# Residual rows kept in HBM during the expert loop, six high-part buffers instead of four, all weight pieces split

### What does this kernel compute?

```
h   = x + mixer(rmsnorm(x))
xt  = rmsnorm(h)
top 4 of 32 experts per token, gates = softmax(top values)
for each expert e, for the tokens that took it:
    gt  = min(xb @ w_gate[e] + b_gate[e], 7)
    up  = clip(xb @ w_up[e] + b_up[e], -7, 7)
    hdn = (up + 1) * (gt * sigmoid(1.702 * gt))
    y   = (hdn @ w_down[e] + b_down[e]) * gate
out = rmsnorm(h + sum of y over the 4 experts of a token)
```

### Which lines change?

The residual rows h are stored to a tensor `h_rows` in HBM as they become ready, and loaded back in one transfer ahead of the last expert's down pieces. h's place in SBUF holds two more high-part buffers, so the ring is six deep and the high parts go five pieces ahead; in the first eight pieces and in the last pass (`tail=True`) it stays at four buffers and three ahead. The plain float32 half of the gate piece is gone: all pieces are split whole. As h is back only late, row sums start later in the last pass: four stand in it and twelve behind it. VectorE's `hT_low_part` moves from i = 4 to i = 3 and `hidden_small` from i = DOWN + 3 to DOWN + 2 in the middle passes.

```diff
-HIGH_RING = 4
-AHEAD = HIGH_RING - 1
+HIGH_RING, TAIL_RING = 6, 4
+AHEAD, TAIL_AHEAD = HIGH_RING - 1, TAIL_RING - 1
-RAW = D_MODEL
...
+        h_rows = nc.dram_tensor("h_rows", [P, NQ, D_MODEL], F32, kind="Internal").ap()
...
-        w_high = over("w_high", ring_at, 0, [P, HIGH_RING, PIECE])
+        high_places = [(ring_at, s * PIECE) for s in range(TAIL_RING)] + [(h_at, s * PIECE) for s in range(HIGH_RING - TAIL_RING)]
+        w_high = [over(f"w_high{s}", *place, [P, PIECE]) for s, place in enumerate(high_places)]
+
+        def high_slot(i, tail=False):
+            return w_high[i % (TAIL_RING if tail else HIGH_RING)]
...
+        def split_at(i, first=False, last=False, before_last=False):
+            if first:
+                return {8: [11, 12], 9: [13, 14], 10: [15], 11: [16]}.get(i, [i + TAIL_AHEAD])
+            if last:
+                return [i + TAIL_AHEAD] if 0 < i and i + TAIL_AHEAD < PIECES + SPLIT_LAST else []
+            return [] if before_last and i == PIECES - 1 else [i + AHEAD]
... (SP, behind the zeroing of y_rows)
+            for n in range(NQ - 1):
+                sp.wait_ge(h_ready, 2 * n + 2)
+                sp.dma_start(h_rows[:, n, :], h[:, n, :]).then_inc(h_stored, 16)
             sp.wait_ge(wout_done, 2 * NQ)
             for i in range(3, 7):
                 load(i, 0)
+            sp.wait_ge(h_ready, 2 * NQ)
+            sp.dma_start(h_rows[:, NQ - 1, :], h[:, NQ - 1, :]).then_inc(h_stored, 16)
... (SP, behind the loop)
             final = expert_at(N_EXPERTS - 1)
+            sp.wait_ge(piece_used, TAIL - PIECES)
+            sp.dma_start(h[:, :, :], h_rows).then_inc(h_back, 16)
             for c, p in enumerate(LAST_DOWN):
... (ScalarE)
-            def high_part(i, b, at, raw=0):
+            def high_part(i, b, at, tail=False):
 
                 act.wait_ge(raw_piece[i], 16 * (b + 1))
-                if not (isinstance(at, int) and at < HIGH_RING):
-                    act.wait_ge(piece_used, at - AHEAD)
-                s.copy(w_high[:, i % HIGH_RING, raw:], w_raw[i][:, raw:]).then_inc(high_ready, 1)
+                if isinstance(at, int) and at == DOWN + TAIL_RING:
+                    act.wait_ge(h_stored, 16 * NQ)
+                if not (isinstance(at, int) and at < TAIL_RING):
+                    act.wait_ge(piece_used, at - (TAIL_AHEAD if tail else AHEAD))
+                s.copy(high_slot(i, tail)[:, :], w_raw[i][:, :]).then_inc(high_ready, 1)
... (act_odd; act_even, dve_odd and dve_even alike)
-                    if i + AHEAD < DOWN:
-                        high_part(i + AHEAD, j + 1, base + i + AHEAD)
-                    elif i + AHEAD < PIECES:
-                        high_part(i + AHEAD, j, base + i + AHEAD)
-                    else:
-                        high_part(i + AHEAD - PIECES, j + 2, base + i + AHEAD, RAW if i + AHEAD == PIECES else 0)
+                    for q in split_at(i, before_last=before_last):
+                        high_part(q % PIECES, j + (1 if q < DOWN else 0 if q < PIECES else 2), base + q)
... (dve_even)
-                    if i == 4:
+                    if i == (4 if first or last else 3):
                         hT_low_part(j)
...
                     if not last and i == DOWN + 2:
                         limit_up_small(j + 1, 3 * h + 2)
-                    if not last and i == DOWN + 3:
                         hidden_small(j + 1)
... (add_row)
                 if k:
                     dve.wait_ge(combined, k)
+                else:
+                    dve.wait_ge(h_back, 16)
...
-            ROW_AT = {0: 0, 4: 1, 6: 2, 7: 3, DOWN + 2: 4, DOWN + 3: 5}
+            ROW_AT = {6: 0, 7: 1, DOWN + 2: 2, DOWN + 3: 3}
...
-            for k in range(6, 11):
+            for k in range(4, 7):
                 add_row(k)
             late_low_part(1, pair[0])
-            for k in range(11, NJ):
+            for k in range(7, NJ):
                 add_row(k)
... (piece_small)
-                        if i == GATE and kk * D_MODEL < RAW:
-                            t.matmul(to[half], rows.bitcast(F32), w_raw[i][:, cols], start=(opens and kk == 0), stop=False)
-                            continue
-                        t.matmul(to[half], rows, w_high[:, i % HIGH_RING, cols], start=(opens and kk == 0), stop=False)
+                        t.matmul(to[half], rows, high_slot(i, tail)[:, cols], start=(opens and kk == 0), stop=False)
```

More of the change, by code:

```diff
@@ L1005, in act_even @@
                         hS_part(N_EXPERTS - 1, xS)
-                    if i + AHEAD < DOWN:
-                        high_part(i + AHEAD, j + 1, base + i + AHEAD)
-                    elif i + AHEAD < PIECES:
-                        high_part(i + AHEAD, j, base + i + AHEAD)
[L1011 to L1014, removed]
+                    for q in split_at(i, first=isinstance(j, int) and j == 0, last=last):
+                        if q < PIECES or not last:
+                            high_part(q % PIECES, j + (1 if q < DOWN else 0 if q < PIECES else 2), base + q, tail=last or (isinstance(base, int) and base + q == DOWN + TAIL_RING - 1))
+                        else:
+                            high_last(q - PIECES, base + q)
                     if i == 0 and not (isinstance(j, int) and j == 0):
@@ L1591, in dve_even @@
                 base = PIECES * j + 8
+                first = isinstance(j, int) and j == 0
                 for i in range(PIECES):
[L1594 to L1600 removed]
+                    for q in split_at(i, first=first, last=last):
+                        if q < PIECES or not last:
+                            low_part(q % PIECES, base + q, tail=last)
+                        else:
+                            low_last(q - PIECES, base + q)
+                    if i == (4 if first or last else 3):
                         hT_low_part(j)
@@ L2009, in transpose_h, with piece @@
                 last.then_inc(h_transposed, 1)
-            def piece(i, at, high, low, to, opens=False):
+            def piece(i, at, high, low, to, opens=False, tail=False):
                 pe.wait_ge(low_ready, at + 1)
@@ L2023, in piece, with piece_small @@
                 last.then_inc(piece_used, 1)
[L2025 removed]
+            def piece_small(i, at, both, to, opens=False, w=None, tail=False):
                 pe.wait_ge(low_ready, at + 1)
@@ L2079, in gate, with up @@
                         between()
-            def up(b, base, high=xT_high, low=xT_low, between=None, fold_gate=None, small=False):
+            def up(b, base, high=xT_high, low=xT_low, between=None, fold_gate=None, small=False, tail=False):
                 if not (isinstance(b, int) and b == 0):
@@ L2089, in up @@
                     if small:
-                        piece_small(UP + i, base + i, xS, U_TO, opens=(i == 0))
+                        piece_small(UP + i, base + i, xS, U_TO, opens=(i == 0), tail=tail)
                     else:
-                        piece(UP + i, base + i, high, low, U_TO)
+                        piece(UP + i, base + i, high, low, U_TO, tail=tail)
                     if i == 2 and fold_gate is not None:
@@ L2153, in _ @@
             turn_gates()
-            up(0, UP, high=x0T_high, low=x0T_low)
+            up(0, UP, high=x0T_high, low=x0T_low, tail=True)
             transpose_x(1)
@@ L2210, in _ @@
                     gate(b, split)
-                    up(b, split + UP)
+                    up(b, split + UP, tail=True)
                     transpose_h(b)
@@ L2214, in _ @@
                     transpose_x(b + 1)
-                    down(b, split + DOWN, unstored=2)
+                    down(b, split + DOWN, unstored=2, tail=True)
 _INS = ['x', 'g_mix', 'w_in', 'b_in', 'conv_w', 'conv_b', 'ln_g', 'ln_b', 'rpb', 'w_out', 'b_out', 'g_ffn',
```

65 lines of the change are left out of this document (29 added, 36 removed).

### What does the profiler show before the change?

How to read it: one execution, slowest core, us unless ns; L and a number is a source line. 1 busy time by engine, 2 the same in 40 slices (tenths; PEclk the granted TensorE clock), 3 DMA queues, 4 the chain that set the end, 5 groups by cost and what they waited for, 6 DMA issues and landing times.

```text
span 1317.7 us, 17627 instructions
## 1 busy us (share of the span) xinstructions
PE 1260.4 (96%) x5719; PEld 1003.1 (76%) x5719; DVE 1223.9 (93%) x1025; ACT 967.6 (73%) x788; POOL 318.1 (24%) x245
## 2 busy tenths in 40 slices
PE   4999989889999999999999999999999999999986
PEld 3887768767878778787778788787887878778763
DVE  6899966699999999999999999999999999999997
ACT  4241665358797979888888888887979797979861
POOL 6001000101131313141404132332322231313252
PEclk9999889989999999999999999999999999999998
DMA  8925791589999999999999999999999999999994
GB/s 281 388 84 144 273 365 37 199 326 405 392 422 399 424 408 414 412 413 421 412 401 411 421 409 422 409 421 410 421 411 422 411 422 409 422 409 412 416 392 145
DMA packets 89961, 481.60 MB, mean 365 GB/s; under 512 B 11017, under 2 KB 11316, under 8 KB 40774
## 3 DMA queue, kind: packets, MB, share of 16 engines
q1 hardware_dynamic: 77742, 448.89, 84.7%
q0 software_dynamic: 10400, 27.14, 6.1%
q10 hardware_dynamic: 1784, 5.14, 1.2%
HBM read 447.46 MB, written 41.66 MB: 371 GB/s over the span
## 4 chain that ended last, share of the span: by engine, by line
PE 79%; DVE 13%; issue 3%; ACT 2%; DMA 2%; POOL 0%; DVEq 0%; SPq 0%; ACTq 0%
PE pair L2020 13%; PE pair L2021 12%; PE pair L2022 12%; PE pair L2036 11%; PE pair L2037 11%; DVE area_m L1189 4%; DVE w_low L1340 3%; PE pair L2007 2%; PE pair L2034 2%; PE pair L2000 2%; PE pair L2043 2%; PE pair L2055 2%; DVE h L1695 1%; PE pair L1797 1%; PE pair L1798 1%
## 5 line engine op out<-in xcount | busy, mean ns | idle before, releaser
L1340 DVE TENSOR_TENSOR w_low<-w_raw,w_high 128x2048 fp32r<-128x2048 f32 x380 | 835.9, 2241 | 26.9 <-ACT w_high L884 24.8
L884 ACT CAST w_high<-w_raw 128x2048 fp32r<-128x2048 f32 x380 | 701.0, 1876 | 157.6 <-PE pair L2022 124.5
L2036 PE MATMUL pair<-w_high,xS 128*128 128x512 f32 x488 | 198.8, 407 | 0.4 <-DVE w_low L1574 0.3
L2020 PE MATMUL pair<-w_high,xT_high 128*128 128x512 f32 x480 | 192.2, 400 | 1.6 <-DVE w_low L1340 1.6
L2037 PE MATMUL pair<-w_low,xS 128*128 128x512 f32 x488 | 190.5, 390 | 0.0
L2021 PE MATMUL pair<-w_low,xT_high 128*128 128x512 f32 x480 | 187.9, 391 | 0.0
L2022 PE MATMUL pair<-w_high,xT_low 128*128 128x512 f32 x480 | 187.3, 390 | 0.0
L2020 PEld LDWEIGHTS pair<-w_high,xT_high 128*128 128x128 f32 x480 | 90.1, 188 | 31.0 <-issue 9.9
L663 POOL DMA_INDIRECT y_rows<-area_m,place_now x30 | 105.1, 3504 | 28.1 <-issue 28.1
L2036 PEld LDWEIGHTS pair<-w_high,xS 128*128 128x128 f32 x488 | 91.7, 188 | 24.2 <-issue 4.2
L2037 PEld LDWEIGHTS pair<-w_low,xS 128*128 128x128 f32 x488 | 91.7, 188 | 22.1 <-issue 3.8
(11 more groups left out here) (375 smaller groups left out, 1874.7 us busy)
## 6 DMA issues: line engine op xcount, KB each, us to landing
w_raw<-in_w_gate SPq DMA_DIRECT2D x128, 1024.0 KB, 10.1
w_raw<-in_w_up SPq DMA_DIRECT2D x128, 1024.0 KB, 11.7
w_raw<-in_w_down SPq DMA_DIRECT2D x128, 1024.0 KB, 11.0
y_rows<-area_a SPq DMA_DIRECT2D x1, 15360.0 KB, 53.4
ring<-in_w_in SPq DMA_DIRECT2D x5, 2048.0 KB, 18.9
y_rows<-area_t SPq DMA_DIRECT2D x1, 9216.0 KB, 30.9
ring<-in_w_out SPq DMA_DIRECT2D x2, 2048.0 KB, 7.9
h<-in_x SPq DMA_DIRECT2D x4, 512.0 KB, 9.4
```

Of the source, the lines that this page charges most:

```text
L884: s.copy(w_high[:, i % HIGH_RING, raw:], w_raw[i][:, raw:]).then_inc(high_ready, 1)
L1340: v.tensor_tensor(w_low[i][:, raw:], w_raw[i][:, raw:], w_high[:, i % HIGH_RING, raw:].bitcast(F32), ALU.subtract).then_inc(low_ready, 1)
L2020: t.matmul(to[half], tok_high, hi, start=(opens and kk == 0), stop=False)
L2036: t.matmul(to[half], rows, w_high[:, i % HIGH_RING, cols], start=(opens and kk == 0), stop=False)
```

### How long did it take before?

| what | us |
|---|---|
| median of 3 runs | 1319.36 (1318.9 to 1319.72) |
| the profiled execution, its own time | 1319.38 |
| its span | 1317.7 |
| PE busy | 1260.4 (96%) |
| PEld busy (weight loads of PE, beside it) | 1003.1 (76%) |
| DVE (VectorE) busy | 1223.9 (93%) |
| ACT (ScalarE) busy | 967.6 (73%) |
| POOL (GpSimd) busy | 318.1 (24%) |
| bytes moved by DMA | 481.60 MB, mean 365 GB/s |

### What was predicted before the run?

PE was taken to bound the loop, with transfers at most 4 us behind at its end, then DVE. 0 for the loop + 4.7 + 5.5 = 10.2 us on 1319.38 gave 1329.6 us, range 1325 to 1334 (chance 0.63).

### Did it help?

Slower: a run takes 0.75% more time than it did.

The changed kernel takes 1329.51 us (median of 5 runs, 1329.0 to 1332.68) against 1319.36 us for the kernel before (median of 5, 1318.29 to 1322.89); the ratio is 1.0075, 95% interval 1.0054 to 1.0097. The forecast was 1329.6 us. The profiled execution took 1329.0 us with a span of 1327.2 us, 9.5 us over the span before. Lines of the kernel have moved: the casts stand at L907, the low parts at L1356, the row sums at L1712, and the two sums that close the tail at L1752.

The account below looks back on a forecast made before the run.

Parts of the forecast that it names:

- What bounds the kernel: Whole kernel: PE bounds the loop, transfers at most 4 us behind at its end, then DVE; transfers need 63 to 64 us a pair.
- No more raw gate piece: Gate pieces of 16 experts: PE saves 0.81 us each, 13.0 us in all; PE pair 61.9 us, DVE 61.7 us.
- Nothing makes the transfers faster: Loop's end: bytes stay, PE falls to the pace of landings; only 2.6 to 4.1 us of 13.0 us could be had.
- Its signs: Late loop: landing times stop growing at 18 to 20 us; PE idles 1 to 2 us a pair in the last third.
- Six high buffers, five ahead: Loop: PE has nothing to be smoothed in the middle, zero gain; ScalarE's earlier wait for landings also costed at zero.
- Residual rows out: Four 0.5 MB stores on SP's queue: nothing waits for them; bounds 0 to 1.2 us, taken as 0.
- Residual rows back and the new wait: Loop's end: 2.10 MB load behind p11 takes 6.0 us, lands at 1273.7; first row sum and tail move 6.1 us later.
- Rows moved to the tail: Tail: second late low part begins 4.7 us later; four more rows behind it cost 5.5 us.
- A: Rival, chance 0.11 (with D): transfers are no limit, all 13.0 us come through; 8.9 us faster, 1310.5 us.
- B: Rival, chance 0.13: transfers bind, but h is back in time for its first row sum; +1.5 us, 1320.9 us.
- C: Rival, chance 0.13: ScalarE's deeper lead makes fold copies wait for landings, PE runs 5.2 us later; 1334.8 us.
- D: Rival, chance within A's 0.11: DVE's 61.7 us against PE's 61.9 can't fill five buffers; adds nothing to the forecast.

Follow-up runs that it names:

- the light loads: Kernel before and changed kernel, each with weight loads (all but the first gate piece) of half the columns, read twice: 1319.45 us (ratio 0.9996) and 1310.21 us (0.9929).
- the dose: Kernel before plus one unread 0.262 MB HBM-to-HBM copy in each of 30 loop turns, 7.9 MB in all: 1332.02 us, 13.3 us longer.
- the lower row of the table: Ring of six, h in HBM: changed kernel with the gate piece's plain half back, 1328.25 us, pair 62.56 us; all split, 1329.51 us, pair 61.70 us.

### Why the prediction held, step by step

*What bounds the kernel* (PE in the loop, transfers one step behind it): shown, by the light loads (0 us for the kernel before, -9.2 us for the change) and by the dose (+13.3 us). The 63 to 64 us a pair for the transfers were right: late pairs of the changed kernel take 63.4 to 64.1 us.

*No more raw gate piece*: forecast pair 61.9 us, measured 61.70; PE's saving is 1.02 us a pair and not 0.81, of which the split makes 0.86 and the lower row of the table the rest. The step holds only with the six buffers. The working called 61.7 us of DVE "barely covered" by PE and looked at sums over a pair; with four buffers the same sums give 63.79 us.

*Nothing makes the transfers faster*: held at its conclusion, that nothing of 13 us reaches the end (casts of p8 to p11 within 0.24 us of before). Its signs were partly off: the PE gaps in the last third were 1.4 to 2.0 us a pair as said, and 2.9 us in the last, but they began at 768.9 (PE 62.13 of 62.70 us in that window), before the last third; landings leveled off at 16 to 17 us, not 18 to 20. The slack of 2.6 to 4.1 us was about 5 us by the dose.

*Six high buffers, five ahead*: this step failed in its reasoning. "In the middle of the loop PE has nothing to be smoothed" was read off a kernel whose plain half piece did the smoothing. Priced at zero beside the kernel before it is right (0.16 us a pair), beside the split it is worth 2.1 us a pair (63.79 less 61.70). In the middle of the loop before there was also one place to smooth: the pair from 638.82 to 703.39 us takes 64.57 us, with a PE wait of 1.6 us for a low part, and 62.57 us in the ring of six with the plain half. The sum didn't suffer, as both stood in one change and the transfers capped the gain.

*Residual rows out*: 0, held to 0.3 us; the first cast of xT_high in the loop begins at 388.15 for 387.89 before.

*Residual rows back and the new wait*: forecast 6.1 us, measured 5.05 us. The load landed at 1272.6, 4.9 us behind p11 (1267.7): a little faster than the lower bound of that step (5.05 us at 415 GB/s), and not at the middle of 6.0 us that it took. The late low part moved by 3.80 us, not 4.7, for the same reason.

*Rows moved to the tail*: forecast 5.5 us, measured 9.36 - 3.80 = 5.56 us.

The sum was 10.2 us and came out at 9.36 us at the last row sum, 9.5 us in the span and 10.15 us between the medians. That the medians fall on 1329.6 so closely is luck: the term at the wait was 0.9 us too dear (4.7 us for 3.80), and the spread from run to run, for which the working had no term, is on the other side (the median is 0.5 us over the profiled run, and the slowest run 3.2 us over the median).

*Rivals*: A is what the change does when transfers are light, to 0.3 us. B's 1320.9 us is what the fastest run without the reload shows, 1320.7, but not its median. C's wait exists, so one of the signs that the prediction had named against itself did show, but it moved neither the last landing nor the time. D didn't show: DVE was 62.57 of 62.70 us busy, and early pairs took PE 61.70 us.

No version with full weight loads beats the kernel before. For the changed kernel bytes are what is left to gain: with half of most weight loads gone it falls to 1310.21 us, while with full loads every saving on PE ended at the landings. For the kernel before fewer bytes alone gain nothing (1319.45 us).

### What carries over to other kernels?

Two resources at 100% in the same windows hide each other: take the one whose backlog grows (landing times by window), and expect savings on the other to end at its slack. Before data is parked in HBM to win buffers, add its way back to the queue at the place where it is needed; here 2.10 MB at the end cost a wait of 5.05 us for the rows themselves, or, with the rows used later, one of 4.19 us for the weights queued behind them. And don't judge buffers by busy sums over a period: look at short windows in it, for the stretch in which one engine idles and the other will be short later; a removed odd piece may have been what kept them level.

### What was not expected of the hardware?

GpSimd's smallest instructions depend on what VectorE reads: 0.18 us beside PSUM operands, up to 2.18 us beside tensor_tensor with two SBUF inputs, and, in the loop, 16.4 us over a row of six. A store issue took 11.73 us over a row of five. The mean y_rows store issue rose from 3592 ns before to 5139 ns in the changed kernel and 6103 ns with the ring of four all split (groups of GpSimd by line, 400 to 1230 us). The widest spread, 1320.7 to 1340.2 us, is that of a kernel in whose profile such a hold came twice ahead of a gather.

One core's loads and stores held 414 to 417 GB/s in every window of 62.7 us from 392.7 to 1270.5 us of the changed kernel, at a DMA share of 1.01 to 1.02.
